# A two-layer attention encoder on one core: moving the exponentials ahead of two copies on ScalarE

## Chip, cores and metric

The kernel runs on one core of a Trainium2 chip. The metric is the device time of one execution in microseconds (us); lower is better. TensorE (PE) multiplies matrices, with PEld its weight loads, VectorE (DVE) and ScalarE (ACT) work on elements, GpSimd (POOL) splits weights, and SyncE (SP) starts most transfers. Each engine takes its own instructions in order and waits on counters (semaphores) that the others raise.

## The reference

The network has two layers over 1024 prompt rows and 32 sample rows, each of width 1024. The change lies in the even layer's attention. With `SEQ` 1024, `CHUNK` 64 and a head width of 64:

```python
def diff_attend(q, k, v, bias, valid, lam):            # heads A: 4 heads of two maps each
    s = einsum('...qhcd,...khcd->...hcqk', q, k) * (DH_A ** -0.5)
    s = where(valid, s + bias, NEG)
    p = softmax(s, axis=-1)
    a = p[..., 0, :, :] - lam * p[..., 1, :, :]
    return einsum('...hqk,...khe->...qhe', a, v)
# heads B: 8 heads, softmax attention over a band of 8 chunks to the left
h = x @ w_in;  mix = concat(rms_norm(oa) * out_scale, ob);  y = mix @ w_out
```

A row sees its own chunk and those before it (B: at most eight before it). The layer's output goes through a layer norm, a SwiGLU network and another norm; then the odd layer follows.

## The kernel before

The even layer works in **eight groups**: four for the A heads (groups 1 to 4, `EV_KINDS` "AAAABBBB") and four for pairs of B heads (groups 5 to 8). A group has nine query tiles, t = 0 to 7 of 128 prompt rows and t = 8 with the 32 sample rows, and two maps m. Step n = 9 (group - 1) + t treats one tile, so there are 72 steps, and a 73rd that only finishes the last tile. In an A group tile t sees (t + 1) x 128 keys, in a B group at most 640; tile 8 sees 544.

The order of each engine's work is written out by hand. In step n **TensorE** runs: the scores of tile n for both maps (L1298, L1299); the first half of *job* n + 9, a third of a projection of the next group into PSUM bank 7 (L1041 to L1043, through `three`); the first two groups of transposes of tile n - 1's weights (L1310; a group is up to four 128 x 128 blocks in one of two PSUM banks); the second half of the job; the *side* transposes (keys and values to token rows L1342, cached keys, output rows L1360); the remaining weight transposes of tile n - 1 (k >= 2, B tiles of over 8 blocks in both maps together); and the products of tile n - 1's weights with the values (L1331). The last group has no jobs, because there is no next group to project for.

**ScalarE** runs in step n: the copies of the first two transposed groups of tile n - 1 out of PSUM (`prob_rows`, L1793); the exponentials of tile n, one for each map, with their sums (`exps`, L1802, each an ACTIVATE and a read of the accumulator); the copies of job n + 9 out of bank 7 (L1729 `eKT`, L1743 `eK`, L1747 `eQH`; key, value and query jobs have i = 0 to 2, 3 to 5 and 6 to 8 in a group); in every third step the high part of a weight (L1843); the side copies; the later `prob_rows`; and the scaled outputs of tile n - 1 (L1812 to L1817).

**VectorE** runs in step n: the maxima of tile n for both maps, which add the bias and leave the negated maximum in `eNm` (L2233); in the A groups the combination of both maps, after the exponentials (L2242 to L2247); the low parts of job n + 9 (L2272 `eK`, L2276 `eQL`), which release bank 7 for the next job; a low part of a weight; and low parts of side copies (L2294, L2297).

These waits tie them together. `exps(n)` waits until both maxima of tile n are done (`e_soft`). `prob_rows(n - 1, k)` waits for the k-th group of transposes. TensorE's `values(n - 1, k)` waits for that copy, and a transposition into a bank waits until the bank's last contents have been copied out (`bank_free`): the side transposes and the third weight group wait for the first or second `prob_rows`. The scores of tile n + 1 wait for the maxima of tile n. TensorE's transposes of tile n come only in step n + 1. After step 72 come the transposes of the last outputs and the output projection (24 jobs).

Of the kernel before, what the change touches and what calls it, by code (L numbers as in the profile page):

```python
# [51 lines left out]
def tile_spec(kind, t):  # L52

    if t == NT:
        nk = CACHE[kind] * P + DEC
        return DEC, SEQ, SEQ, nk, (WINDOW[kind] - CACHE[kind] - 1) * P, NT
    j0 = max(0, t + 1 - WINDOW[kind])
    nk = (t + 1 - j0) * P
    return P, t * P, j0 * P, nk, WINDOW[kind] * P - nk, j0


def key_blocks(nk):
    return [(j * P, min(P, nk - j * P)) for j in range(-(-nk // P))]
# [97 lines left out]
EV_STEPS = TILES * len(EV_KINDS)  # L161
# [12 lines left out]
def prob_blocks(n):  # L174

    kind = EV_KINDS[n // TILES]
    nk = tile_spec(kind, n % TILES)[3]
    blocks = [(m, j) for m in range(P_MAPS[kind]) for j in range(len(key_blocks(nk)))]
    return [blocks[a:a + 4] for a in range(0, len(blocks), 4)]
# [144 lines left out]
def build(nc, io):  # L324
    ctx = ExitStack()
    with ctx:
# [248 lines left out]
        def e_unit_slot(u):  # L575
            return (BASE["EV"]["units"] + u) % 2

        def e_split_unit(n):

            g, t = n // TILES, n % TILES  # L580
            return 3 * g + 4 + t // 3 if t % 3 == 1 and g < EV_LAST else None
# [4 lines left out]
        def e_prob(n, m):  # L586
            width = SEQ if EV_KINDS[n // TILES] == "A" else 5 * P
            return eProb[:, n % 2, m * width:(m + 1) * width]
# [937 lines left out]
        def _(act):  # L1526
# [191 lines left out]
            def even_layer():  # L1718
# [12 lines left out]
                def job(j):  # L1731
                    q, i = j // TILES, j % TILES
                    act.wait_ge(S["d_done"], e_jobs(j + 1))
                    src, c = e_job_bank(j), i % 3
                    first, n = EV_CHUNKS[c]
                    if i < 6:
                        staged(q, i, src[:, 0:n])
                    if i // 3 == 1:
                        return
                    if i < 3:  # L1740
                        for m in range(MAPS):
                            for a, w, col in e_key_columns(c):
                                ins = act.activation(eK[q % 2][own[0], m, col:col + w], src[own[m], a:a + w], ACT.Copy)  # L1743
                    else:
                        for m in range(MAPS):
                            for half in range(2):
                                ins = act.activation(eQH[own[half], m, first:first + n], src[own[m], 0:n], ACT.Copy, scale=HD ** -0.5)  # L1747
                    ins.then_inc(S["e_hi"], 1)
# [32 lines left out]
                def side(n):  # L1781
                    for what, g, k in side_groups(n):
                        if what in "kv":
                            token_rows(what, g, k)
                        elif what == "cache":
                            cache_keys(g)
                        else:
                            output_high(g, k)

                def prob_rows(n, k):  # L1790
                    act.wait_ge(S["e_t"], EV_T["p", n, k] + 1)
                    b = len(prob_blocks(n)[k])
                    act.activation(eProbT[:, 4 * k:4 * k + b, :], e_tbank(("p", n, k))[:, 0:b, :], ACT.Copy)\  # L1793
                        .then_inc(e_evicted(("p", n, k))[0], 1)

                def exps(n):
                    g, t = n // TILES, n % TILES
                    nq, nk = tile_spec(EV_KINDS[g], t)[0], tile_spec(EV_KINDS[g], t)[3]
                    act.wait_ge(S["e_soft"], MAPS * (n + 1))
                    for m in range(MAPS):  # L1800
                        pr = e_prob(n, m)[0:nq, 0:nk]
                        act.activation(pr, pr, ACT.Exp, bias=eNm[0:nq, t, m:m + 1], scale=-1.0,  # L1802
                                       accum_out=eSm[0:nq, t, m:m + 1]).then_inc(S["e_exps"], 1)

                def output_rows(n):
                    g, t = n // TILES, n % TILES
                    nq = DEC if t == NT else P
                    act.wait_ge(S["e_rcp"], n + 1)
                    act.wait_ge(S["e_pv"], n + 1)
                    if EV_KINDS[g] == "A":  # L1810
                        rc = eRc[0:nq, t, 0:1]
                        act.activation(eO[0:nq, g % 2, t, :], e_out(n)[0:nq], ACT.Copy, scale=rc)  # L1812
                        act.activation(eJunk[0:nq, :], e_out(n)[0:nq], ACT.Square, scale=rc,
                                       accum_out=eSsq[0:nq, g % 2, t:t + 1]).then_inc(S["e_onorm"], 1)
                        return
                    act.activation(eO[0:nq, g % 2, t, own[0]], e_out(n)[0:nq, own[0]], ACT.Copy, scale=eRc[0:nq, t, 0:1])
                    act.activation(eO[0:nq, g % 2, t, own[1]], e_out(n)[0:nq, own[1]], ACT.Copy,  # L1817
                                   scale=eRc[0:nq, t, 1:2]).then_inc(S["e_onorm"], 1)

                def deviations(g):  # L1820
                    act.wait_ge(S["e_onorm"], TILES * (g + 1))
                    act.activation(eSsq[:, g % 2, 0:NT], eSsq[:, g % 2, 0:NT], ACT.Sqrt, bias=eps[:, :], scale=1.0 / P)
                    act.activation(eSsq[0:DEC, g % 2, NT:TILES], eSsq[0:DEC, g % 2, NT:TILES], ACT.Sqrt, bias=eps[0:DEC, :],
                                   scale=1.0 / P).then_inc(S["e_rms"], 1)
                    act.activation(warm[:, :], zero[:, :], ACT.Exp)
# [5 lines left out]
                cache_keys(0)  # L1831
                for n in range(EV_STEPS + 1):
                    groups = len(prob_blocks(n - 1)) if n else 0
                    for k in range(min(2, groups)):
                        prob_rows(n - 1, k)
                    if n < EV_STEPS:
                        exps(n)
                    if n + TILES < EV_STEPS:
                        job(n + TILES)
                    if e_split_unit(n) is not None:  # L1840
                        u = e_split_unit(n)
                        act.wait_ge(w_loaded[e_unit_slot(u)], (BASE["EV"]["units"] + u) // 2 * 32)
                        act.activation(WH[e_unit_slot(u)][:, :], w_raw[:, e_unit_slot(u), :], ACT.Copy).then_inc(S["w_split"], 1)  # L1843
                    side(n)
                    for k in range(2, groups):
                        prob_rows(n - 1, k)
                    if n:
                        output_rows(n - 1)
                        if n % TILES == 0 and EV_KINDS[n // TILES - 1] == "A":
                            deviations(n // TILES - 1)  # L1850
                for k in range(3):
                    output_high(EV_LAST, k)
                end_phase()

            even_layer()

            def layer_norm(phase, n, last=False):
# [100 lines left out]
            for t in range(NT + 1):  # L1958
                nq = P if t < NT else DEC
                for half in range(2):  # L1960
                    n = 2 * t + half
# [518 lines left out]
```

## Time and profile before

| what | value |
|---|---|
| time, median of three runs | 3463.55 us (3451.79 to 3466.87) |
| the profiled execution: its time / its span | 3461.37 us / 3459.6 us |
| PE / PEld busy | 3018.3 us (87%) / 2807.3 us (81%) |
| DVE / ACT / POOL busy | 1437.1 (42%) / 951.1 (27%) / 749.1 us (22%) |
| mean granted TensorE clock | 0.925 |
| chain that ended last | PE 71%, DVE 14%, ACT 8%, issue 3% |
| attention steps of the even layer | about 153 to 742 us of the span |

The granted clock is given as a share of 2.4 GHz: 1.00 is 2.4 GHz, 0.50 is 1.2 GHz. Busy shares over the whole span say little here, as the attention steps take a sixth of it. A timeline row gives start and duration in us, engine, line, operation, tile written and read, shape, and where it applies the idle time before it with what ended that.

### The profile page before, as it was taken

How to read it: one execution, taken by the hardware profiler on the slowest of the kernel's cores; microseconds unless marked ns; L12 is line 12 of the kernel's file. 1: busy time of each engine (PE TensorE's matmuls, PEld its weight loads, DVE VectorE, ACT ScalarE, POOL GpSimd, SP SyncE). 2: the span in 40 equal slices, each digit the busy share in tenths (PEclk: the TensorE clock that was granted, in tenths of full speed). 3: DMA queues.
4: the chain of work that ended last, by engine and by line, in shares of the span. 5: the costliest groups of instructions: out<-in, count | busy, mean ns of one | idle time of the engine just before them, and what ended most of it. 6: DMA issues, size and time to landing. Idle time of an engine off the chain costs nothing.

```text
span 3459.6 us, 47715 instructions
## 1 busy us (share of the span) xinstructions
PE 3018.3 (87%) x17994; PEld 2807.3 (81%) x18097; DVE 1437.1 (42%) x3446; ACT 951.1 (27%) x2259; POOL 749.1 (22%) x395
## 2 busy tenths in 40 slices
PE   1789889999699999999696667799997999999996
PEld 1688888888699999999565555588877999999994
DVE  0255644322332223222539888735443222332233
ACT  1366665530400111011432222243442011101113
POOL 0200000012234333343001111021102333333330
PEclk9999999989899999999876676699998999999998
DMA  6312111131011111111000000010001111111111
GB/s 141 91 53 63 60 47 47 47 148 40 25 43 49 45 46 42 44 46 49 5 11 17 16 24 22 8 34 15 28 13 31 40 51 43 48 36 55 42 30 50
DMA packets 220834, 150.76 MB, mean 44 GB/s; under 512 B 28082, under 2 KB 200434, under 8 KB 220466
## 3 DMA queue, kind: packets, MB, share of 16 engines
q1 hardware_dynamic: 207952, 143.50, 13.6%
q10 hardware_dynamic: 12770, 5.79, 1.2%
q8 instruction: 68, 1.11, 0.1%
q14 instruction: 44, 0.36, 0.0%
HBM read 121.09 MB, written 28.16 MB: 43 GB/s over the span
## 4 chain that ended last, share of the span: by engine, by line
PE 71%; DVE 14%; ACT 8%; issue 3%; DMA 1%; ACTq 1%; POOL 0%; DVEq 0%; PEldq 0%; POOLq 0%
PE ps L1041 20%; PE ps L1043 19%; PE ps L1042 19%; DVE sel_mask L2002 4%; PE ps L1153 3%; ACT xf L1876 2%; ACT eProb L1802 2%; PE ps L1331 1%; DMA y_park<-ystage 1%; DVE Y L2172 1%; PE ps L1310 1%; PE ps L1425 1%; PE ps L1065 1%; DVE yc L2351 1%; ACT eProbT L1793 1%
## 5 line engine op out<-in xcount | busy, mean ns | idle before, releaser
L1041 PE MATMUL ps<-Xh,w_hi 128*128 128x352 f32 (+3 forms) x3216 | 1063.9, 331 | 131.2 <-PEq L1226 77.6
L1042 PE MATMUL ps<-Xl,w_hi 128*128 128x352 f32 (+3 forms) x3216 | 1044.8, 325 | 0.0
L1043 PE MATMUL ps<-Xh,w_lo 128*128 128x352 f32 (+3 forms) x3216 | 1044.6, 325 | 0.0
L1041 PEld LDWEIGHTS ps<-Xh,w_hi 128*128 128x128 f32 (+1 forms) x3216 | 613.0, 191 | 143.7 <-issue 78.2
L883 POOL TENSOR_TENSOR w_hi<-w_raw,zero 128x1024 fp32r<-128x1024 f32 x154 | 290.7, 1887 | 1843.0 <-PE ps L1043 1184.6
L1042 PEld LDWEIGHTS ps<-Xl,w_hi 128*128 128x128 f32 (+1 forms) x3216 | 614.2, 191 | 0.5
L1043 PEld LDWEIGHTS ps<-Xh,w_lo 128*128 128x128 f32 (+1 forms) x3216 | 612.2, 190 | 0.5
L2387 DVE TENSOR_TENSOR hid_f<-ps,gate_s 128x352 f32<-128x352 f32 x132 | 69.2, 524 | 813.5 <-PE ps L1043 813.5
L885 POOL TENSOR_TENSOR w_lo<-w_raw,w_hi 128x1024 fp32r<-128x1024 f32 x154 | 373.8, 2427 | 12.1
L2394 DVE TENSOR_TENSOR Y<-ps,Y 128x352 f32<-128x352 f32 x528 | 274.7, 524 | 212.4 <-PE ps L1043 212.4
L1041 PE MATMUL ps<-Hh,w_hi 128*128 128x352 f32 x1056 | 343.6, 325 | 9.9 <-DVE Hl L2389 9.9
L1043 PE MATMUL ps<-Hh,w_lo 128*128 128x352 f32 x1056 | 340.7, 323 | 0.0
L1042 PE MATMUL ps<-Hl,w_hi 128*128 128x352 f32 x1056 | 338.8, 321 | 0.0
L1907 ACT ACTIVATE gate_s<-ps 128x352 f32<-128x352 f32 x132 | 61.4, 465 | 868.6 <-PE ps L1043 868.6
L1041 PEld LDWEIGHTS ps<-Hh,w_hi 128*128 128x128 f32 x1056 | 198.4, 188 | 16.0 <-DVE Hl L2389 16.0
L1042 PEld LDWEIGHTS ps<-Hl,w_hi 128*128 128x128 f32 x1056 | 198.4, 188 | 0.0
L1043 PEld LDWEIGHTS ps<-Hh,w_lo 128*128 128x128 f32 x1056 | 197.8, 187 | 0.0
L1911 ACT ACTIVATE Hh<-hid_f 128x352 fp32r<-128x352 f32 x132 | 65.8, 499 | 468.0 <-DVE hid_f L2387 468.0
L2002 DVE TENSOR_SCALAR_CACHE_REDUCE sel_mask<-acc_s,trial 128x384 bf16<-128x384 f32 (+6 forms) x224 | 190.9, 916 | 1.1
L1120 PE MATMUL ps<-KTC,QTC 64*128 64x256 f32 (+2 forms) x144 | 70.6, 618 | 73.9 <-DVE mxC L2061 73.9
L1331 PE MATMUL ps<-eV,eProbT 128*128 128x64 f32 (+1 forms) x888 | 115.3, 279 | 13.3 <-ACT eProbT L1793 13.3
L2389 DVE TENSOR_TENSOR Hl<-hid_f,Hh 128x352 fp32r<-128x352 f32 x132 | 95.4, 723 | 74.6 <-ACT Hh L1911 74.6
(231 smaller groups left out, 3710.9 us busy)
## 6 DMA issues: line engine op xcount, KB each, us to landing
w_raw<-in_w_ffn_in_dram SPq DMA_DIRECT2D x176, 256.0 KB, 3.2
w_raw<-in_w_ffn_out_dram SPq DMA_DIRECT2D x88, 256.0 KB, 2.7
w_raw<-in_w_in_even_dram SPq DMA_DIRECT2D x48, 256.0 KB, 3.4
w_raw<-in_w_in_odd_dram SPq DMA_DIRECT2D x26, 256.0 KB, 3.4
Y<-y_park SPq DMA_DIRECT2D x2, 2112.0 KB, 20.5
x_in<-in_x_prompt_dram SPq DMA_DIRECT2D x8, 512.0 KB, 7.5
y_park<-ystage SPq DMA_DIRECT2D x16, 256.0 KB, 4.0
w_raw<-in_w_out_even_dram SPq DMA_DIRECT2D x16, 256.0 KB, 3.3
```

Of the source, the lines that this page charges most:

```text
L883: pool.tensor_tensor(view(WH[w][:, :]), raw, zeros, ALU.add).then_inc(S["w_split"], 1)
L885: pool.tensor_tensor(view(WL[w][:, :]), raw, view(WH[w][:, :]).bitcast(F32), ALU.subtract).then_inc(S["w_split"], 1)
L1041: pe.matmul(out, wh, hi, start=first, stop=False)
L1042: pe.matmul(out, wh, lo, start=False, stop=False)
L1043: return pe.matmul(out, wl, hi, start=False, stop=last)
L1120: mm = pe.matmul(out, M[kind].QT[h, qs], M[kind].KT[h, keys], start=True, stop=True)
L1153: mm = pe.matmul(ps[0:nq, 1 + t % 2, oc], M[kind].probT[0:w, m, j, 0:nq], M[kind].v_tm[0:w, v0 + j, vc], start=(j == 0), stop=(j == last))
L1331: mm = pe.matmul(e_out(n)[:, cols], eProbT[:, 4 * k + b, :], eV[g % 2][:, v0 + j, cols], start=(j == 0), stop=(j == last))
L2002: step(dve.tensor_scalar(sel_mask[0:nq, cols], acc_s[0:nq, cols], trial[0:nq, n:n + 1].bitcast(F32), None, ALU.is_ge, ALU.add, accum_out=n ...
L2387: dve.tensor_tensor(hid_f[:, b, cs], ps[:, 3 + c, 0:CH], gate_s[:, b, c, :], ALU.mult).then_inc(S["hid"], 1)
L2389: dve.tensor_tensor(Hl[:, b, cs], hid_f[:, b, cs], Hh[:, b, cs].bitcast(F32), ALU.subtract).then_inc(S["hidl"], 1)
L2394: dve.tensor_tensor(Y[:, m, cs], ps[:, j % 6, 0:CH], Y[:, m, cs], ALU.add).then_inc(S["dve_ev"], 1)
```

## The change

In ScalarE's program for the even layer, `exps(n)` is put ahead of the loop over `prob_rows(n - 1, 0)` and `prob_rows(n - 1, 1)`. No instruction is added or removed; the instructions of the other engines, their order and every wait stay.

```diff
                 for n in range(EV_STEPS + 1):
                     groups = len(prob_blocks(n - 1)) if n else 0
+                    if n < EV_STEPS:
+                        exps(n)
                     for k in range(min(2, groups)):
                         prob_rows(n - 1, k)
-                    if n < EV_STEPS:
-                        exps(n)
                     if n + TILES < EV_STEPS:
                         job(n + TILES)
```

## Rows read from the trace of the kernel before

**Rows 1.** The chain of waits between 153 and 742 us, by line

```profile
by line: PE ps L1041 12.8%; PE ps L1043 11.3%; PE ps L1042 11.2%; ACT eProb L1802 8.8%; PE ps L1331 8.6%; PE ps L1310 7.0%; ACT eProbT L1793 6.1%; DVE eQL L2276 5.1%; ACT eQH L1747 4.7%; PE ps L1298 4.3%; PE ps L1299 4.2%; DVE eK L2272 3.5%
```

**Rows 2.** What TensorE waited for, 153 to 742 us: total, times, longest (us)

```profile
PE ps L1041 <- DVE eK L2272: 21.5, 19, 2.1
...
PE ps L1041 <- DVE eQL L2276: 20.9, 14, 2.3
...
PE ps L1331 <- ACT eProbT L1793: 13.3, 15, 2.4
```

**Rows 3.** What ScalarE waited for, 153 to 742 us, same columns

```profile
ACT eProbT L1793 <- PE ps L1310: 193.0, 71, 5.7
```

**Rows 4.** Stretches: length, busy us of PE, PEld, DVE, ACT, POOL, clock, DMA, GB/s

```profile
533.00:615.00 82.00, 75.24 (x512) 71.94 (x513) 30.42 (x100) 44.58 (x117) 3.67 (x6) 0.96 0.17 50
...
697.00:742.00 45.00, 40.91 (x274) 35.98 (x275) 14.63 (x67) 26.90 (x74) 0.00 (x0) 0.86 0.64 252
```

**Rows 5.** Timeline, step 69 (group 8, tile 6): start, duration, instruction

```profile
724.36 1.08 ACT L1793 ACTIVATE eProbT<-ps 128x512 f32<-128x512 f32 x2 [1.25 <-PE ps L1310]
...
724.90 0.08 DVE L2233 DVE_READ_ACCUMULATOR2_ANT eNm<- 128x1 f32 x1
...
725.01 0.44 PE L1310 MATMUL ps<-ident,eProb 128*128 128x128 f32 x2 [0.25 <-ACT eProbT L1793]
...
725.29 1.90 PE L1331 MATMUL ps<-eV,eProbT 128*128 128x64 f32 x16
...
726.86 0.20 ACT L1802 ACTIVATION_READ_ACCUMULATOR eProb<-eProb,eNm 128x1 f32 x1
...
727.39 0.66 PE L1331 MATMUL ps<-eV,eProbT 128*128 128x64 f32 x4 [0.20 <-ACT eProbT L1793]
```

**Rows 6.** Timeline, step 64 (group 8, tile 1)

```profile
699.93 0.38 ACT L1793 ACTIVATE eProbT<-ps 128x256 f32<-128x256 f32 x1 [0.82 <-PE ps L1310]
...
699.97 0.08 DVE L2233 DVE_READ_ACCUMULATOR2_ANT eNm<- 128x1 f32 x1
...
700.46 1.09 PE L1331 MATMUL ps<-eV,eProbT 128*128 128x64 f32 x4 [0.56 <-ACT eProbT L1793]
...
701.11 0.19 ACT L1802 ACTIVATION_READ_ACCUMULATOR eProb<-eProb,eNm 128x1 f32 x1
```

**Rows 7.** Timeline, step 23 (group 3, tile 5)

```profile
342.19 0.77 ACT L1793 ACTIVATE eProbT<-ps 128x512 f32<-128x512 f32 x2 [2.23 <-PE ps L1310]
...
342.19 0.09 DVE L2233 DVE_READ_ACCUMULATOR2_ANT eNm<- 128x1 f32 x1
...
343.71 0.49 PE L1342 MATMUL ps<-ident,eKT 128*128 128x128 f32 x3
...
344.47 1.28 PE L1331 MATMUL ps<-eV,eProbT 128*128 128x128 f32 x10
...
344.59 0.20 ACT L1802 ACTIVATION_READ_ACCUMULATOR eProb<-eProb,eNm 128x1 f32 x1
```

**Rows 8.** Timeline, step 26 (group 3, tile 8)

```profile
371.51 0.07 DVE L2233 DVE_READ_ACCUMULATOR2_ANT eNm<- 32x1 f32 x1
...
371.67 0.60 ACT L1793 ACTIVATE eProbT<-ps 128x512 f32<-128x512 f32 x1 [0.25 <-PE ps L1310]
...
373.63 1.64 ACT L1747 ACTIVATE eQH<-ps 64x288 fp32r<-64x288 f32 x4
```

**Rows 9.** Timeline, step 24 (group 3, tile 6)

```profile
349.26 0.08 DVE L2233 DVE_READ_ACCUMULATOR2_ANT eNm<- 128x1 f32 x1
...
349.95 0.87 ACT L1793 ACTIVATE eProbT<-ps 128x512 f32<-128x512 f32 x2 [3.29 <-PE ps L1310]
...
351.91 0.34 PE L1043 MATMUL ps<-Xh,w_lo 128*128 128x384 f32 x1
...
352.76 0.47 ACT L1747 ACTIVATE eQH<-ps 64x384 fp32r<-64x384 f32 x1
```

**Rows 10.** A stretch, columns as in rows 4

```profile
692.00:709.00 17.00, 15.48 (x65) 13.95 (x66) 4.60 (x32) 6.92 (x23) 0.29 (x1) 0.51 0.86 331
```

## The prediction

> **What bounds the kernel here.** The change touches only ScalarE's order in the 72 attention steps, so I read first the chain of waits of that stretch, 153 to 742 us [rows 1]. TensorE's lines lead it, but the exponentials are on it with 8.8%, 52 us of 589, and the copies of transposed weights with 6.1%. Next, what TensorE waited for [rows 2]: 42.4 us ahead of a job, for VectorE's low parts of the last job (they come behind ScalarE's copies of it, and those behind the exponentials), and 13.3 us ahead of the values, for the copies of transposed weights. ScalarE itself stood idle for 193 us in 71 steps, waiting for the transposes that `prob_rows` copies [rows 3]. That idle time is what the new order fills. What it risks is the mirror image: the exponentials of tile n wait for both maxima of tile n, and now the copies of tile n - 1 are queued behind that wait and behind the exponentials. TensorE's values and its bank-bound transposes wait for these copies.
>
> So one comparison decides each step. **T** is the start of the first copy, **M** the end of the second maximum (the reading of `eNm`), **R** the length of the copies, **X** that of both exponentials (they overlap the copy by about 0.1 us), **E** their end in the old order. ScalarE then ends both at E + (M - T) where M > T, and never before M + X + R. If M + X < T, the exponentials go into idle time and whatever waited for them comes earlier; if M + X > T, the copies start at M + X and not at T.
>
> **Steps with a job, early tiles.** In tiles 0, 1, 3 and 4 of the groups 2 to 7, M + X lies before T or at most 0.5 us behind it, and the job's copies started at the end of the job in both orders. I take 0 for them; the cover is the second half of the job, 1.8 to 2.8 us of TensorE's work.
>
> **Tile 5 of an A group** [rows 7]. M is 342.28 and T 342.19, E is 344.79. The copies now end at 344.88, the first of them 0.3 us before. TensorE was at the side transposes at 343.71 and at the values at 344.47, 0.76 us apart. The side transposes need the bank of the first copy, so they start at about 344.65 and the values at 345.4 to 345.6. A fourth side group that needs the second copy lies in this too. Loss 1.1 us; the next job has no wait that absorbs it, and the job copied here is a value job whose copy (`eKT`) isn't late.
>
> **Tile 8 of an A group** [rows 8]. M is 371.58. The second copy ended at 372.27, the query copies began at 373.63, so the exponentials took 1.56 with the overlap. New: 371.58 + 1.56 + two copies of 0.55 = 374.24, and the query copies start 0.6 us later. The next job waits for their low part [rows 2], so this is a loss one for one. The same reading in steps 8, 17 and 35 gives 1.15, 0.6 and 0.9; mean 0.8.
>
> **Tile 2 of an A group.** The same reading (steps 2, 11, 20 and 29) gives a key copy 0.4 us later, again ahead of a waiting job.
>
> **Tile 6 of an A group** [rows 9] is where the change helps. M is 349.34, T 349.95: both pieces end 0.61 us earlier, at 352.26. The job ends at 352.25, and the query copies begin there and not at 352.76. Gain 0.5; with 0.4 in step 15 I take 0.45. Tile 7 gives 0.1.
>
> Sum for an A group: 1.1 + 0.8 + 0.4 - 0.45 - 0.1 = 1.75 us later, four groups **+7.0 us**.
>
> **B groups 5 to 7.** The same readings give: tile 2 later by 0.26, 0.66 and 0.34; tile 5 earlier by 0.5 three times (the copy of a side bank holds up the third weight group); tile 8 earlier by 0.41 and 0.46 in groups 6 and 7, where the TensorE clock is low and T late, and 0.06 later in group 5; tiles 6 and 7 together earlier by 0.5 over all three groups. Sum 1.3 - 1.5 - 0.8 - 0.5 = **-1.5 us**; I take -1.7 from the unrounded ones. In a B group TensorE is busy 75.2 of 82 us [rows 4], so more than 6.8 us a group isn't there to be won.
>
> **Group 8, which has no jobs.** Here the transposes of tile n - 1 come right behind the scores of tile n, so T comes before or at M and nothing stands between them and the values. Tile 6 [rows 5]: T 724.36, M 724.98, E 727.06. X is 727.06 - (725.44 - 0.11) = 1.73. The first copy starts at 724.98 + 1.73 = 726.71 and no longer at 724.36, 2.35 us later. The third weight group, at 725.01, waits for its bank, and the values behind it start at 727.65 and no longer at 725.29. Of this 0.4 us comes back: the values' last four pieces stood at 727.39 behind a third copy that was itself behind the exponentials (TensorE idle 0.20, and the whole run 2.76 us long; unbroken it is 2.35). Loss 1.95. The scores of the next tile come behind the values, and its maxima behind those, so nothing catches up. Tile 1 [rows 6]: the exponentials end at 701.30, M is 700.05, T 699.93; both pieces end at 701.42, the copy before ended at 700.31, loss 1.1 to 1.2, with the values at 700.46 going to 701.65. By tile, 0 to 8: 0.45, 1.2, 1.05, 1.3, 2.3, 2.0, 1.95, 1.95, 2.0, together **+14.1 us**. TensorE's idle time ahead of L1331 in 697 to 742 should grow by about this; the stretch has 45 us with TensorE busy 40.9 [rows 4]. The output projection starts behind it, whose loads have long landed, so it moves with it.
>
> **The clock.** In the last steps of group 7 and the first of group 8 the granted clock is 0.51 for 17 us, with TensorE busy 15.5 of them [rows 10], that is 1.2 GHz; it went low after steps in which TensorE ran short products with idle time between. The new stalls of 2.3 us in each large tile of group 8 make more of such time. The nearest row bounds it: of 40.9 us busy in 697 to 742, some 11 lie in the low stretch and 30 at 2.4 GHz [rows 4, 10]; if all ran at 1.2 GHz that would add up to 30 us, less what the stalls absorb. Below, it is 0 if the clock stays. I take 3 us, about one more fall for 7 us with TensorE nearly always busy (half of 7 is 3.5), and keep 0 and 15 as ends.
> The Trainium skill (TensorE: Matmul & The Clock Gate, Part 1: The HAM clock gate) puts it as a rule that the throttled state is the default and that activity releases it. By that rule the thinned-out group 8 would run at the low clock in good part, which is the second rival below; the trace agrees in direction alone.
>
> **Sum.** 7.0 - 1.7 + 14.1 + 3 = 22.4 us later. The profiled execution took 3461.4 us, which gives 3483.8; it lies 2.2 us below the median of the runs, on which the sum gives 3486.
>
> **Rivals.**
> 1. *The exponentials leave the chain* (not slower). They fill the 193 us of idle time [rows 3] and the job waits shrink. It is so where M + X comes before T, which the tiles 0, 1 and 3 do, and where the job's copies stand behind the exponentials, as in rows 9. Adding all the time between a job's end and the start of its copies gives 1.7 us an A group and 1.3 a B group, 10.7 us in all; with every delay hidden that is 3453 us. It decides from M < T - X, or from a TensorE that is late with something else at the values; rows 5 to 8 speak against it. In group 8 it would need M 2.3 us sooner. Even then it is 0.3%, no more than a measurement can tell from no change.
> 2. *The clock falls in group 8 too*: 19.4 + 15 = 34 us, 3498. For it: idle stretches of over 2 us per step, in rows that had 0.2. Against: after 709 us the clock held with weaker gaps in six steps.
> 3. *The losses are halved*, since TensorE overlaps more than I give it (the job steps' 7.0 goes, group 8 gives 11): 10 to 13 us, 3475, within 0.5%.
>
> **Chances.** About 0.5% is what a measurement of this kernel can tell from no change; that is 17.3 us, or 3480.9 us. Forecast 0.46; clock 0.19; halved 0.31; not slower 0.04. The forecast's own spread is 5 us either way and lets about a sixth of it fall within 0.5%. That gives slower 0.58, same 0.40, faster 0.02. The range takes the halved case and most of the clock case: 3468 to 3503.
>
> **What would show it.** In the profile of after: in group 8 the copies (L1793) start behind the exponentials and TensorE idles over 2 us ahead of L1331, with `eProbT` as what it waited for at 13.3 + 14 us or more between 153 us and the end of the steps; ScalarE waits mostly at L1802 for VectorE's `eNm` and no longer at L1793; the wait of L1041 for `eQL` falls a little; steps 0 to 62 last 5 us longer, the steps of group 8 14 to 20. It would be wrong if the values in group 8 didn't move, if group 3's step 23 showed no stall at the side transposes, or if the clock at 0.50 covered much more of group 8 or of the projection behind it.

## The result and the profile after

The changed kernel takes **3488.32 us** (median of 4 runs, 3484.23 to 3492.98) against 3463.07 us (4 runs, 3451.79 to 3466.87) for the kernel before: 25.3 us more, a ratio of 1.0078 (95% interval 1.0059 to 1.0098). The profiled execution has a span of 3482.4 us, 22.8 us over that of before. ScalarE's busy time is 954.9 us and was 951.1, TensorE's is 9 us longer (3027.3 us), and the mean granted clock is 0.911 and was 0.925.

ScalarE's waits between 153 and 770 us show the new order (total us, times, longest us). Where it waited 193 us for transposes [rows 3], it now waits for VectorE's maxima:

```profile
ACT eProb L1802 <- DVE eNm L2233: 142.1, 68, 3.8
ACT eKT L1729 <- PE ps L1043: 41.7, 31, 4.8
ACT eO L1816 <- PE ps L1331: 41.6, 30, 3.8
ACT eProbT L1793 <- PE ps L1310: 13.3, 15, 2.7
```

TensorE's waits in the same stretch, to be set against [rows 2]:

```profile
PE ps L1041 <- DVE eK L2272: 19.1, 18, 2.1
PE ps L1331 <- ACT eProbT L1793: 18.1, 16, 2.6
PE ps L1041 <- DVE eQL L2276: 14.6, 14, 1.5
PE ps L1360 <- ACT eProbT L1793: 9.8, 6, 2.5
PE ps L1310 <- ACT eProbT L1793: 4.1, 3, 2.5
PE ps L1342 <- ACT eProbT L1793: 3.9, 4, 1.0
```

The waits ahead of a job fell from 42.4 to 33.7 us: the intended gain is there. The waits for copies of transposed weights rose from 15.1 us, of which 13.3 were at the values (L1331), to 35.9 us at the four lines shown. Only half of these are at the values; the rest stands at the side transposes (L1342, L1360) and the third weight group (L1310), which wait for the bank that the copy empties.

Where the time went is best read in stretches that run from the last maximum of one group's tile 0 to that of the next, and for group 8 to the first matmul of the output projection. Length, busy us of PE, PEld, DVE, ACT and POOL, clock, DMA share, GB/s. First before, groups 2, 6 and 8:

```profile
228.58:303.46 74.88, 66.62 (x429) 63.18 (x430) 44.45 (x131) 47.25 (x124) 2.70 (x2) 0.96 0.18 56
530.61:610.88 80.27, 73.51 (x509) 70.27 (x511) 30.43 (x101) 44.44 (x116) 3.67 (x6) 0.98 0.17 51
692.68:746.65 53.97, 47.45 (x309) 41.75 (x309) 16.27 (x71) 31.38 (x87) 0.00 (x0) 0.84 0.58 222
```

and the same three in the changed kernel:

```profile
229.31:303.58 74.27, 64.58 (x429) 60.07 (x431) 44.71 (x131) 47.68 (x124) 2.63 (x2) 1.00 0.19 56
529.32:609.80 80.48, 74.73 (x509) 70.79 (x511) 30.25 (x101) 45.32 (x116) 3.67 (x6) 0.96 0.17 51
691.68:766.29 74.61, 56.79 (x309) 50.10 (x310) 16.59 (x72) 32.15 (x87) 0.02 (x1) 0.71 0.42 160
```

**Group 8 is the loss**: 54.0 us became 74.6, 20.6 more, against the 22.8 us by which the span grew. TensorE's idle time in it (length less busy) went from 6.5 to 17.8 us, 11.3 more; its busy time for the same matmuls from 47.45 to 56.79, 9.3 more, with the clock at 0.71 and not 0.84. Groups 1 to 7 together, from the last maximum of tile 0 in group 1 to that in group 8, took 537.3 us before (155.37 to 692.68) and 536.8 us after (154.89 to 691.68). Group 2 shows why that hides two things: its idle time grew from 8.3 to 9.7 us, and the 6 us of low clock (0.96 of 74.88, at half speed) are gone, which took 2.0 us off the busy time. Group 1, where little low clock was there to lose (4.9 us before, 4.0 after), got longer: 74.4 us and not 73.2.

Step 69 of the changed kernel, to be read against [rows 5]:

```profile
731.90 0.08 DVE L2233 DVE_READ_ACCUMULATOR2_ANT eNm<- 128x1 f32 x1
732.02 0.83 ACT L1802 ACTIVATE eProb<-eProb,eNm 128x640 f32<-128x640 f32 x1 [1.92 <-DVE eNm L2233]
...
733.57 0.19 ACT L1802 ACTIVATION_READ_ACCUMULATOR eProb<-eProb,eNm 128x1 f32 x1
733.66 1.49 ACT L1793 ACTIVATE eProbT<-ps 128x512 f32<-128x512 f32 x3
...
734.29 0.44 PE L1310 MATMUL ps<-ident,eProb 128*128 128x128 f32 x2 [2.53 <-ACT eProbT L1793]
734.56 3.30 PE L1331 MATMUL ps<-eV,eProbT 128*128 128x64 f32 x20
```

The exponentials start 0.04 us behind the second maximum, the copies follow them, and TensorE has been idle for 2.53 us when the third weight group can start; before it was 0.25. From the maximum to the values it is 2.58 us, and was 0.31: 2.27 later, forecast 2.35. The values then run as one piece, as forecast, but take 3.30 us, because the clock falls in them:

```profile
735.00:742.00 7.00, 7.00 (x34) 6.36 (x32) 1.78 (x7) 1.33 (x4) 0.00 (x0) 0.55 0.01 1
```

Step 23 of the changed kernel, against [rows 7]:

```profile
340.84 0.09 DVE L2233 DVE_READ_ACCUMULATOR2_ANT eNm<- 128x1 f32 x1
340.96 0.94 ACT L1802 ACTIVATE eProb<-eProb,eNm 128x768 f32<-128x768 f32 x1 [2.29 <-DVE eNm L2233]
...
342.73 0.19 ACT L1802 ACTIVATION_READ_ACCUMULATOR eProb<-eProb,eNm 128x1 f32 x1
342.82 0.74 ACT L1793 ACTIVATE eProbT<-ps 128x512 f32<-128x512 f32 x2
...
343.54 0.52 PE L1342 MATMUL ps<-ident,eKT 128*128 128x128 f32 x3 [0.97 <-ACT eProbT L1793]
...
344.33 1.28 PE L1331 MATMUL ps<-eV,eProbT 128*128 128x128 f32 x10
```

From the maximum to the values it is 3.40 us and was 2.19: 1.2 us, forecast 1.1, and the stall stands at the side transposes, where the forecast put it.

### The profile page after: what moved, and what is told of

The parts are those of the page before. It is cut to its first block, busy times and chain, and to the rows that moved or that the text cites. A ratio compares the mean times of both kernels' runs of the same rounds, so it can differ in the third digit from the quotient of the medians.

```text
span 3482.4 us, 47727 instructions
## 1 busy us (share of the span) xinstructions
PE 3027.3 (87%) x18006; PEld 2808.1 (81%) x18097; DVE 1438.5 (41%) x3446; ACT 954.9 (27%) x2259; POOL 748.3 (21%) x395
## 4 chain that ended last, share of the span: by engine, by line
PE 70%; DVE 16%; ACT 8%; issue 3%; DMA 1%; ACTq 1%; POOL 0%; DVEq 0%; PEldq 0%; POOLq 0%
PE ps L1041 20%; PE ps L1043 19%; PE ps L1042 19%; DVE sel_mask L2002 4%; PE ps L1153 3%; PE ps L1331 2%; ACT xf L1876 2%; DMA y_park<-ystage 1%; ACT eProb L1802 1%; DVE Y L2172 1%; PE ps L1425 1%; ACT eQH L1747 1%; PE ps L1065 1%; DVE yc L2351 1%; DVE eQL L2276 1%
## 5 line engine op out<-in xcount | busy, mean ns | idle before, releaser
L1041 PEld LDWEIGHTS ps<-Hh,w_hi 128*128 128x128 f32 x1056 | 198.4, 188 | 16.1 <-DVE Hl L2389 16.1
L1802 ACT ACTIVATE eProb<-eProb,eNm 128x640 f32<-128x640 f32 (+5 forms) x144 | 104.9, 730 | 142.1 <-DVE eNm L2233 142.1
L1331 PE MATMUL ps<-eV,eProbT 128*128 128x64 f32 (+1 forms) x888 | 120.5, 288 | 18.4 <-ACT eProbT L1793 18.1
```

Source lines behind the costliest of these rows:

```text
L1041: pe.matmul(out, wh, hi, start=first, stop=False)
L1331: mm = pe.matmul(e_out(n)[:, cols], eProbT[:, 4 * k + b, :], eV[g % 2][:, v0 + j, cols], start=(j == 0), stop=(j == last))
```

## The experiments

Eight kernels ran beside the kernel before. The theory: in group 8 the copies, and with them the values, start by M + X - T later, and this with the low clock that it brings is nearly all of the loss. A kernel's profile is one execution; its time and ratio are from 4 to 12 runs, beside 23 or 29 of the kernel before.

### Old order in group 8 alone

```diff
+                    first = n < TILES * EV_LAST
+                    if n < EV_STEPS and first:
+                        exps(n)
                     for k in range(min(2, groups)):
                         prob_rows(n - 1, k)
-                    if n < EV_STEPS:
+                    if n < EV_STEPS and not first:
                         exps(n)
```

(against the kernel before.)

> New order in groups 1 to 7, old order in group 8. My theory (the copies that group 8's values wait for start 1 to 2.4 us later, and this is nearly all of the loss): group 8, from the last maximum of its tile 0 to the first matmul of the output projection, takes 54 us as in the kernel before and not 74.6 us, steps 9 to 62 show the same small stalls and gains as the changed kernel, and the time is within 5 us of the kernel before (ratio 0.999 to 1.002). Rival (the order hurts all groups, and the clock only hid it there): group 8 is back at 54 us, but groups 1 to 7 now cost 5 to 10 us, ratio 1.002 to 1.003.

Measured: 3461.3 us against 3464.05, ratio 0.9985 (0.9972 to 0.9997). Groups 2 and 8:

```profile
230.00:304.33 74.33, 64.62 (x429) 60.12 (x431) 44.71 (x132) 47.73 (x124) 2.77 (x2) 1.00 0.18 56
692.63:746.33 53.70, 47.26 (x309) 41.56 (x308) 16.27 (x72) 31.28 (x87) 0.01 (x1) 0.84 0.58 223
```

Group 8 is back at 53.7 us, and the whole loss with it; the rival falls. What is left of the change is no loss, and at most a small gain: the interval ends just under 1, and the profile has 537.4 us in groups 1 to 7 where the kernel before has 537.3.

### New order in group 8 alone

```diff
-                    first = n < TILES * EV_LAST
+                    first = n >= TILES * EV_LAST
```

(against the kernel just above.)

> Old order in groups 1 to 7, new order in group 8. My theory: group 8 takes 72 to 76 us as in the changed kernel, the time is 18 to 24 us over the kernel before (ratio 1.005 to 1.007). Rival (the loss needs the state that groups 1 to 7 leave behind, such as the clock at the entry of group 8): group 8 takes 66 to 70 us and the ratio is 1.003 to 1.004.

Measured: 3495.79 us, 31.7 over the kernel before, where 18 to 24 were expected; ratio 1.0090 (1.0076 to 1.0104). Group 8 takes 80.0 us and not 72 to 76. Groups 2 and 8:

```profile
227.94:302.84 74.90, 66.59 (x430) 63.21 (x431) 44.46 (x132) 47.19 (x124) 2.82 (x2) 0.96 0.18 56
697.01:777.03 80.02, 63.58 (x309) 56.35 (x308) 16.81 (x71) 32.15 (x87) 0.00 (x0) 0.64 0.39 150
```

Group 8's idle time is 16.4 us, about as in the changed kernel, but TensorE is busy 63.6 us with the clock at 0.64. So the low clock in the new order of group 8 costs 9 to 16 us over the 47.45 of before. And groups 1 to 7 took 542.1 us, 5.3 more than in the new order: two profiles of the same old order there differ by 4.8 us (537.3 and 542.1), nearly all of it by the clock in groups 5 to 7.

### The wait for each map

```diff
-                    act.wait_ge(S["e_soft"], MAPS * (n + 1))
                     for m in range(MAPS):
+                        act.wait_ge(S["e_soft"], MAPS * n + m + 1)
                         pr = e_prob(n, m)[0:nq, 0:nk]
```

(against the changed kernel.)

> The changed order, but the exponentials of a map wait for the maximum of that map alone, so that the first runs beside the second maximum. If the delay of the copies is the time by which maxima and exponentials end after the transposes, it falls by the length of one maximum (0.4 to 0.95 us a step): in group 8 by about 6 us in all, from 14 to 8 us of stalls; in groups 1 to 4 the stalls at tiles 2, 5 and 8 nearly go and groups 1 to 7 come out 3 us faster than in the old order at the same clock. Time 3470 to 3477 us against 3488 of the changed kernel. Rival (what costs is the place in the order, ScalarE's exponentials ahead of the copies, and not when the maxima end): no change from the changed kernel, 3485 to 3492.

Measured: 3464.27 us, ratio 1.0008 (0.9996 to 1.002): 24 us off the changed kernel, where 11 to 18 were expected. Group 2, group 8, and then step 69:

```profile
227.80:299.96 72.16, 64.14 (x429) 60.12 (x431) 44.71 (x132) 48.23 (x125) 2.51 (x2) 1.00 0.19 58
682.12:743.82 61.70, 46.58 (x308) 41.17 (x308) 16.48 (x72) 31.80 (x87) 0.02 (x1) 0.86 0.51 194
```

```profile
717.91 0.08 DVE L2233 DVE_READ_ACCUMULATOR2_ANT eNm<- 128x1 f32 x1
718.03 0.83 ACT L1802 ACTIVATE eProb<-eProb,eNm 128x640 f32<-128x640 f32 x1 [1.17 <-DVE eNm L2233]
718.67 0.08 DVE L2233 DVE_READ_ACCUMULATOR2_ANT eNm<- 128x1 f32 x1
...
720.30 0.44 PE L1310 MATMUL ps<-ident,eProb 128*128 128x128 f32 x2 [1.77 <-ACT eProbT L1793]
```

The first exponential now starts behind the first maximum and 0.72 us before the end of the second; TensorE's idle time in the step is 1.77 us and was 2.53, less by 0.76. The first map's exponentials run beside the second maximum, so the delay M + X - T shrinks by one maximum, and the rival (the place in the order as such) falls. The expectation held for what is left of the stalls: group 8 is 7.7 us over the 54.0 of before, with 15.1 us of idle time for 6.5, so 8.6 more where 8 were expected. The drop from the changed kernel's 17.8 is only 2.7 us, because that kernel had fewer than the 14 us of stalls that the expectation started from. Groups 1 to 4 each have 1.7 us less idle time (groups 2 and 3: 8.0 and not 9.7). It missed the clock: busy time in group 8 is back at 46.6 us, and groups 1 to 7 took 527.0 us, 9.8 less than in the changed kernel, where I expected about 8.

### Matmuls to fill the stall

```diff
+                def filler(times):
+                    name, count = job_done(EV_STEPS - 1)
+                    pe.wait_ge(S[name], count)
+                    for _ in range(times):
+                        pe.matmul(ps[:, 7, 0:512], eQH[:, 0, 0:P], eK[EV_LAST % 2][:, 0, 0:512], start=True, stop=True)
...
                     for k in range(min(2, groups)):
                         prob_transposes(n - 1, k)
+                    if TILES * EV_LAST < n < EV_STEPS:
+                        filler(6)
```

(against the changed kernel.)

> The changed kernel with six more matmuls of 512 columns in each step of group 8 with scores except the first, behind the transposes of the weights, into a PSUM bank that is free there; their results are not used. They take 1.3 us at 2.4 GHz and 2.6 us at 1.2 GHz and lie in the time in which TensorE waits for the copies (2.5 us in the large tiles). Clock theory (6 of the 20.6 us of group 8 are low clock that the idle time brings): the low stretches after tile 3 of group 8 go, group 8 takes 66 to 70 us, the time is 4 to 8 us below the changed kernel. Rival (the clock is low in group 8 for another reason, or the matmuls of 64 columns that follow bring it down): as much low clock as before, group 8 at 75 us or more.

Measured: 3477.59 us, ratio 1.0034 (1.0021 to 1.0047), 11 us below the changed kernel by adding work, where 4 to 8 were expected. Group 8:

```profile
693.00:760.27 67.27, 56.58 (x356) 48.98 (x356) 16.36 (x71) 32.06 (x87) 0.01 (x1) 0.90 0.47 178
```

67.3 us, inside the expected 66 to 70, with the clock at 0.90. By the trace's record of the granted clock, 13.6 us at 1.2 GHz are left (16.9 in the kernel before, 43.9 in the changed kernel), of which 3.4 lie behind tile 3, where none was expected. So the idle time brought most of the low clock in the changed kernel's group 8. With it filled the group is 13.3 us over the 54.0 of before, near the 14.1 of the forecast for the stalls alone.

### The wait for each map, and the old order in group 8

(The diffs of the first and the third kernel together.)

> The wait for each map alone with the new order in groups 1 to 7, and the old order in group 8. If the two parts add up, groups 1 to 7 take 527 us as in the run with the wait for each map, group 8 takes 54 us as in the old order, and the attention steps end 10 us earlier than in the kernel before: 3451 to 3456 us, ratio 0.997. Rival (the gain of groups 1 to 7 hangs on what group 8 does, or is the chance of one profile): 3460 to 3466.

Measured: 3454.81 us against 3461.94, ratio 0.9981 (0.9971 to 0.9990), the fastest of all; expected were 3451 to 3456 us and a ratio of 0.997. Groups 2 and 8:

```profile
226.88:299.02 72.14, 64.12 (x429) 60.10 (x431) 44.70 (x132) 48.23 (x125) 2.67 (x2) 1.00 0.19 58
681.21:729.75 48.54, 41.91 (x309) 36.94 (x310) 16.23 (x72) 31.14 (x87) 0.02 (x1) 0.96 0.64 247
```

Groups 1 to 7 took 526.5 us, so the two parts add up in the profile. Of the 10.8 us by which these groups are shorter than before, 5.0 are idle time and 5.8 TensorE's busy time, that is, mostly clock. The whole kernel gained 7 us, less than the 10 that the expectation took from the groups. The group 8 of this profile had the clock at 0.96; that isn't the kernel's merit, as the old order's group 8 took 54.0, 53.7, 48.5, 48.6 and 47.2 us in five profiles, with 6.4 to 6.9 us of idle time in each.

### The changed kernel again

(No diff.)

> The changed kernel once more, for what of its profile is steady. The idle time of TensorE should be the same to 0.3 us in each group (9.7 in groups 2 to 4, 17.8 in group 8) and groups 2 to 4 have no low clock, if order sets these. The low clock in group 8, 43 us in the first profile and 58 with the old order ahead of it, may be anything between 35 and 60 us, and group 8 70 to 82 us long with it. Rival: the missing low clock of groups 2 to 4 was chance, and 6 us of it a group are back.

Measured: 3490.39 us, ratio 1.0081 (1.0061 to 1.0101). Groups 2 and 8:

```profile
230.16:304.45 74.29, 64.57 (x428) 60.07 (x430) 44.72 (x131) 47.68 (x124) 2.72 (x2) 1.00 0.18 56
693.05:773.10 80.05, 61.09 (x309) 54.68 (x310) 16.76 (x71) 32.12 (x87) 0.01 (x1) 0.71 0.39 150
```

Group 2 is the same to 0.1 us, with no low clock. Group 8 isn't: 80.05 us with 19.0 idle, against 74.6 with 17.8, which is outside the 0.3 us that I gave its idle time. It has 47.2 us of low clock, inside the expected 35 to 60, and where it lies differs from one execution to the next.

### The old order with the wait for each map

```diff
-                    act.wait_ge(S["e_soft"], MAPS * (n + 1))
                     for m in range(MAPS):
+                        act.wait_ge(S["e_soft"], MAPS * n + m + 1)
                         pr = e_prob(n, m)[0:nq, 0:nk]
```

(against the kernel before.)

> The kernel before with the exponentials of a map waiting for that map's maximum alone. In the old order they stand behind the copies, which end after the second maximum in nearly all steps, so the earlier release is not used: 3462 to 3466 us, ratio 0.999 to 1.001, if what the wait for each map repaired was the delay M + X - T of the new order. Rival (the finer wait is worth something by itself): 3 us or more faster.

Measured: 3465.48 us against 3461.94, ratio 0.9994 (0.9979 to 1.001): no change. The finer wait is worth something only where the exponentials stand ahead of the copies.

```profile
228.46:303.11 74.65, 66.68 (x429) 63.26 (x431) 44.47 (x132) 47.32 (x124) 2.76 (x2) 0.95 0.18 56
```

### Tile 8 of the A groups in the old order

```diff
-                    first = n < TILES * EV_LAST
+                    first = n < TILES * EV_LAST and not (EV_KINDS[n // TILES] == "A" and n % TILES == NT)
```

(against the kernel with the old order in group 8.)

> As with the old order in group 8 alone, but tile 8 of groups 1 to 4 keeps the old order too. By the readings this takes 0.6 to 1.1 us of TensorE's idle time out of each of these groups (9.7 to about 8.9). In the old order the clock fell behind the idle gaps of 1.95 us ahead of tile 8's job and of 1.8 us ahead of the next tile's; the new order made these 1.2 and 1.4 with 1.5. Theory: the spread of the idle time over more gaps kept the clock up, so with the second gap whole again (1.7 to 1.8 us) one low stretch of 3.4 us comes back in some of the groups 2 to 4, and each costs 1.7 us. Rival (the low clock goes with the first gap alone): none comes back, and these groups take 73.3 us against 74.1 to 74.3.

Measured: 3459.46 us against 3461.94, ratio 0.9997 (0.9985 to 1.0008). Groups 2 and 8:

```profile
229.22:304.14 74.92, 65.97 (x429) 61.69 (x430) 44.85 (x132) 47.86 (x124) 2.62 (x2) 0.98 0.18 56
693.75:740.97 47.22, 40.33 (x309) 35.38 (x308) 16.17 (x72) 31.20 (x87) 0.03 (x1) 1.00 0.66 253
```

The idle time of group 2 fell to 9.0 us from 9.7, as the readings of tile 8 said, but one low stretch came back (0.98 of 74.92, 3 us), in each of groups 2, 3 and 4, and group 2 takes 74.9 us and not 74.3. TensorE's gap ahead of the next job is 2.18 us there, where the new order had two of 1.42 and 1.48 us. So the theory held in these groups, though the gap became longer than the expected 1.7 to 1.8 us: the low clock came back with the long gap, and removing 0.7 us of idle time cost more than it gave. That it is the cut of the idle time and nothing else that moves with it is argued from these profiles, not shown. Over the whole kernel this is too small to tell.

## Why the prediction was right

The forecast was 22.4 us later and 3486 us; measured are 25.3 us and 3488.3. The total holds, and so does the mechanism of its main term, but two terms of the sum were mis-sized, mostly by the clock, and they cancelled. That the total came within 3 us is in this part luck. One of the prediction's own signs of being wrong also came true: the clock at 0.50 covers 43.9 us of group 8, and 16.9 before.

- **Group 8's stalls, forecast +14.1 us.** Right in mechanism and near in size: idle time grew by 11.3 us in the first profile, 12.5 and 9.9 in the other two of this order, and with the clock held up by filling matmuls the group was 13.3 us longer. Single steps came within 0.1 us (step 69: 2.27 for 2.35). Undoing the order there removed the loss, and in step 69 the wait for each map took off the 0.76 us that one maximum is worth. By steps, tiles 0 to 6 grew by 9.8 us where the forecast had 10.25; what is missing lies in tiles 7 and 8, 1.5 us for 3.95. The clock was mostly low there, and TensorE's own transposes then last longer and cover some of the wait. Step 69 shows it, in the changed kernel at the full clock (first two rows), and in the kernel with the new order in group 8 alone at the low clock:

```profile
730.70 1.06 PE L1310 MATMUL ps<-ident,eProb 128*128 128x128 f32 x8
...
734.29 0.44 PE L1310 MATMUL ps<-ident,eProb 128*128 128x128 f32 x2 [2.53 <-ACT eProbT L1793]
```

```profile
740.57 1.93 PE L1310 MATMUL ps<-ident,eProb 128*128 128x128 f32 x8
...
743.94 0.45 PE L1310 MATMUL ps<-ident,eProb 128*128 128x128 f32 x2 [1.45 <-ACT eProbT L1793]
```

  The transposes are 0.87 us longer and the wait behind them 1.08 us shorter. The forecast also put all of this idle time ahead of L1331, at 13.3 + 14 us or more; there it is 18.1, since in most large tiles TensorE already stops at the transposes before it. (The forecast's own figures by tile add up to 14.2, and those of groups 5 to 7 to -1.5 where it took -1.7; neither matters.)
- **The clock in group 8, forecast +3 us, with 0 and 15 as ends.** This is the term that failed in size: TensorE was busy 9.3 us longer in the first profile, 13.6 and 16.1 in the others, the last just past the upper end. Even that is counted from a profile of before with 16.9 us of low clock in group 8; in three of the five profiles of the old order TensorE was busy there for only 40.3 to 42.0 us and not 47.45. The second rival had been put at 15. Its counter-argument was that the clock had held in six steps behind 709 us; but the waits for these copies there were 0.16 to 0.35 us in one piece, not 2.5.
- **Groups 1 to 4, forecast +7.0 us.** The idle time grew less than read: 0.6, 1.4, 1.5 and 1.8 us, 5.4 in all, for 1.75 a group. What the sum left out is that groups 2 to 4 mostly hold two low stretches each in the old order, and none in the new: none in the six profiles of the new order, with and without the wait for each map, and 4.0 to 6.8 us each in the three of the old. In these groups that gave back about what the stalls took, in group 2 from 74.9 to 74.3 us; in group 1 it didn't. The four together took 297.1 us before and 296.9 after.
- **Groups 5 to 7, forecast -1.7 us.** Idle time fell by 1.3, 1.0 and 1.2 us, 3.4 in all before rounding, so this gain was twice the forecast. Their clock differs from one execution to the next by more than that.
- **Groups 1 to 7 as a whole, forecast +5.3 us**, came out at about -3 us: 536.8, 537.4, 537.4 and 537.5 us in four profiles of the new order without the wait for each map, 537.3, 541.2 and 542.1 in three of the old. The idle time grew by 2.0 us in the first pair (5.4 less 3.4), and the clock took back that and more, for which the sum had no term. This and the clock of group 8 are the two errors that cancelled.
- **Behind the attention** nothing in the code differs, and the sum had nothing there. The rows of the centring in the layer norms give the first and the last start; the first of these kernels is the kernel before, the second the changed one, the third the one with the old order in group 8:

```profile
L2345 DVE TENSOR_TENSOR yc<-Y,ps x12: 3080/3086/3089, 846.0 to 3409.6; 128x2816 f32<-128x2816 f32 x12
```

```profile
L2345 DVE TENSOR_TENSOR yc<-Y,ps x12: 3080/3088/3090, 865.5 to 3432.5; 128x2816 f32<-128x2816 f32 x12
```

```profile
L2348 DVE TENSOR_TENSOR yc<-Y,ps x12: 3079/3086/3089, 845.5 to 3416.6; 128x2816 f32<-128x2816 f32 x12
```

  The stretch between is 2563.6, 2567.0 and 2571.1 us. TensorE is busy in it for 2308.5, 2312.0 and 2314.7 us and idle for 255.1, 255.0 and 256.4: the scatter of 8 us in the same work is mostly its clock. So the 3.4 us more that the changed kernel's profile has there can't be laid to the change, and differences below that size are read from the attention alone.
- **The rivals.** That the exponentials leave the chain was right for the job waits (8.7 us less of them, for a bound of 10.7), and shows in the whole kernel once the delay is taken away: with the wait for each map and the old order in group 8 the kernel is 7 us faster than before, a ratio of 0.9981, part of it by the clock. That the losses are halved didn't happen.

Open: why the clock of groups 5 to 8 takes different courses with the same order. Each of groups 5 to 7 has one gap of 2.38 to 2.43 us in every profile; in group 5 the clock falls behind it in all but the first profiles of before and after. No experiment here sets it.

## What to carry to other kernels

Before moving an instruction ahead of others on an in-order engine, compare in each kind of step the time at which its input is there plus its own length with the time at which the others' input was there; look at the last group on its own, because work that covered a late copy in all other groups may be missing there. If the moved work waits for several producers at once, split the wait so that its first part starts with the first of them. And ask of a stall of TensorE what it costs twice: once as idle time, and once for the matmuls behind it, which may run at half the clock. In group 8 they did with waits of up to 2.6 us a step, and with waits of 1.8 us (the wait for each map) TensorE's busy time stayed at 46.6 us.

## What the runs showed of the hardware

- The cost of idle time in group 8 about doubled through the clock: 11.3, 12.5 and 9.9 us more idle time came with 9.3, 13.6 and 16.1 us of longer busy time in three profiles, and 48 more matmuls (six in each of eight steps) made the kernel 11 us faster. I had expected the second part to be 3 us. The Trainium skill (TensorE: Matmul & The Clock Gate, Part 1: The HAM clock gate) has the throttled state as the default that activity releases. These runs agree: with the stalls filled by matmuls the clock of group 8 was 0.90, without them 0.71.
- In groups 2 to 4 the clock did not go with the sum of the idle time but with how it was cut. With 8.3 us of it in group 2 and gaps of 1.95 and 1.80 us the clock fell twice, with 9.7 us and no gap over 1.5 us never, and with 9.0 us and a gap of 2.18 us once. This is no rule for other groups: in group 1 it stayed up behind a gap of 1.95 us, and in group 5 of the kernel before behind one of 2.43 us.
